# Expert stage: a register-addressed tile read in place, fewer copies, and a fourth landing region

### Which function is being tuned?

```python
def _moe_sublayer(x, ...):
    ht = _rms(x, ffn_norm_g).reshape(T, D)
    g_prob = jax.nn.softmax(ht @ w_router_group + b_router_group, axis=-1)
    p_group, g_sel = lax.top_k(g_prob, 1)
    e_logit = (ht @ w_router_expert + b_router_expert).reshape(T, 4, 4)[jnp.arange(T), g_sel[:, 0]]
    top_val, top_idx = lax.top_k(e_logit, 2)
    w_top = jax.nn.softmax(top_val, axis=-1) * p_group
    combine = ...                      # (T, 16), zero but for the two chosen experts
    for e in range(16):
        hid = jax.nn.silu(ht @ w_expert_gate[e]) * (ht @ w_expert_up[e])
        y = y + combine[:, e:e + 1] * (hid @ w_expert_down[e])
    return x + y.reshape(B, S, D)
```

### Which lines change?

- Every group of four lanes (a block, eight in all) now holds one lane read straight from the unit at an address from a register of TensorE, two static lanes, and one copied tile; block 7 has one lane of the first kind and three static ones. So 8 tiles of a unit are read by a register, 7 are copied (VectorE 4, ScalarE 3).
- The copies live in seven kept tiles, and E_DYN becomes a third region of 32 KB. The split region beside the sorted rows serves unit 3 alone, and the other units go round three regions.
- A region is free when TensorE has used the whole unit and the copies are made; TensorE waits for all eight pieces of a unit before its first block.
- The order of the experts (E_ORD) is computed before the 0/1 matrices, four values are loaded by one call, and VectorE's first copies stand between the two halves of the matrices.

```diff
     def region_of(u):
-        return u % 3
+        return u if u < 4 else (u - 4) % 3
     def on_side(u):
-        return u < 16 and region_of(u) == 2
+        return u == 3
...
-        if u < 3:
-            return [(("full", ("no", 7)), None, ("full", ("out", "nsa", 15)))[u]]
-        return [("e_static", u - 3), ("e_copied", u - 3), *(["gu_done"] if u == 17 else [])]
+        if u < 4:
+            return [("full", ("no", 7) if u == 0 else ("out", "nsa", 15))]
+        return [(name, u - 4 if u < 7 else u - 3) for name in ("e_used", "e_copied")]
...
+            def know():
+                w.wait_ge(L.at("ord"))
+                if plan["ready"]:
+                    for j in (0, 8):
+                        values = nc.values_load_multi_w_load_instructions(
+                            E_ORD[0:1, j:j + 4], engines=[mybir.EngineType.PE], min_val=0, max_val=15)[1]
+                        experts.update(zip(range(j, j + 4), values))
+            def weights_of(u, b, lane):
+                if lane in (1, 2) or b == 7 and lane:
+                    return tile_of(u, 2 * b + min(lane, 2) - 1)
+                if lane == 3:
+                    return E_KEPT[b].rearrange("p (a n) -> p a n", a=2) if on_side(u) else E_KEPT[b]
+                if not experts:
+                    return tile_of(u, 0)
+                return landing(u, bass.DynSlice(experts[straight(b)], 1)).rearrange(
+                    "p j a n -> p (j a) n" if on_side(u) else "p j n -> p (j n)")
+            def up(u, blocks):
+                for b in blocks:
+                    if b == 7:
+                        ps = bank(7, ("e_last", u))
+                    else:
+                        ps = bank(b, ("e_gu", b)) if u == 0 else place[("e_gu", b)]
+                    w.wait_ge(L.at(*pieces(u), ("e_xs", b // 4, u)))
+                    if b < 7:
+                        w.wait_ge(L.at(("e_dyn", u, b)))
+                    for lane in range(4):
+                        out = ps[32 * lane:32 * lane + 32, :]
...
+                        m = e.matmul(out, sorted_rows(b // 4, u, 4 * (b % 4) + lane), weights_of(u, b, lane),
+                                     start=u == 0 or b == 7, stop=u == 15 or b == 7)
...
+                    if b == (6 if u else 7):
+                        names += [("e_used", u), *(["gu_done"] if u == 15 else [])]
+                    m.then_inc(*L.up(mm_done, *names))
...
             counts()
             pick(0, 0, 4)
             pick(1, 0, 5)
+            know()
+            up(0, range(4))
             pick(0, 1, 6)
-            static_up(0, range(4))
             pick(1, 1, 7)
-            for g in range(4):
-                dynamic_up(0, g)
+            up(0, range(4, 8))
             for u in range(1, 16):
-                static_up(u, range(1))
+                up(u, range(1))
                 if u < 15:
                     pick(u + 1, 0, 7)
-                static_up(u, range(1, 4))
-                for g in (3, 0, 1):
-                    dynamic_up(u, g)
+                up(u, (1, 2, 3, 7, 4, 5))
                 if u < 15:
                     pick(u + 1, 1, 7)
-                dynamic_up(u, 2)
+                up(u, (6,))
```

More of the change, by code:

```diff
@@ L146, in _program @@
         "vc", "ks", "kw", "r_w", "moe")}
-    e_landed = [[sig(f"e{r}_{i}_landed", 16) for i in range(8)] for r in range(3)]
+    e_landed = [[sig(f"e{r}_{i}_landed", 16) for i in range(8)] for r in range(4)]
     xres_landed, last_stored = sig("xres_landed", 16), sig("last_stored", 16)
@@ L317, in _program, with straight, kept @@
     E_RES = E_XS[:, 1, 0:8, :].rearrange("p q (t n) -> p q t n", t=2)
-    E_ROUND = [flat.rearrange("p (j n) -> p j n", n=512) for flat in (AR[:, 0:8192], E_RING[:])] + [E_XS[:, 0]]
+    E_ROUND = [flat.rearrange("p (j n) -> p j n", n=512) for flat in (AR[:, 0:8192], E_RING[:], E_DYN[:])]
     E_SIDE = E_XS[:, :, :, 256:512].rearrange("p a c n -> p c a n")
-    N_DYN = 15
+    E_KEPT = [AR[:, 10240 + 512 * i:10752 + 512 * i] for i in range(6)] + [E_HID[:, 2560:3072]]
+    E_LINE = MOD[:].rearrange("p l k v -> p (l k v)")[:, 0:256]
+    def straight(b):
+        return b + 4 * (b // 4)
+    def kept(b):
+        return 4 + straight(b)
     def region_of(u):
-        return u % 3
+        return u if u < 4 else (u - 4) % 3
     def on_side(u):
-        return u < 16 and region_of(u) == 2
+        return u == 3
     def landing(u, experts):
@@ L1419, in counts @@
                     *L.up(mm_done, ("full", ("cnt",))))
-                keep_warm(bank(6, ("idle",)), 24)
+                keep_warm(bank(6, ("idle",)), 18)
                 del held[6]
@@ L1424, in pick @@
                 ps = bank(b, ("pk", c, half))
-                w.wait_ge(L.at(("P", half), ("rowl", c)))
-                for n, (x, tb) in enumerate(itertools.product((HH_, HL_), range(2))):
+                w.wait_ge(L.at(("rowl", c)))
+                for n, (tb, x) in enumerate(itertools.product(range(2), (HH_, HL_))):
+                    w.wait_ge(L.at(("P", half, tb)))
                     m = e.matmul(ps[:], x[:, c, 128 * tb:128 * tb + 128], E_P[tb][:, 512 * half:512 * half + 512],
@@ L1441, in late @@
                 m.then_inc(*L.up(mm_done, ("full", ("e_late", half))))
[L1443 to L1449, removed]
+            experts = {}
@@ L1450, in static_up @@
                         if on_side(u):
                             out = out.rearrange("p (a n) -> p a n", a=2)
[L1452 to L1472, removed]
@@ new lines, in up @@
+                        m = e.matmul(out, sorted_rows(b // 4, u, 4 * (b % 4) + lane), weights_of(u, b, lane),
+                                     start=u == 0 or b == 7, stop=u == 15 or b == 7)
+                    names = [("dyn_used", u, b)]
+                    if b == 7:
+                        names.append(("full", ("e_last", u)))
+                    elif u == 15:
+                        names.append(("full", ("e_gu", b)))
+                    if b == 3:
+                        names.append(("e_rows", u))
@@ L1484, in down @@
                 ps = bank((2, 3, 0, 1, 4, 5)[(8 * q + b) % 6], ("slots_out", q, b))
-                half, g = divmod(b, 4)
-                w.wait_ge(L.at(("e_hs", half), *(pieces(u, (2 * g, 2 * g + 1)) if half == 0 else
-                                               [("e_dyn", u, j) for j in range(4 * g, min(4 * g + 4, N_DYN))])))
+                w.wait_ge(L.at(("e_hs", b // 4), *pieces(u)))
+                if b < 7:
+                    w.wait_ge(L.at(("e_dyn", u, b)))
                 for k in range(2):
                     for l in range(4):
[L1490 to L1495, removed]
+                        source = weights_of(u, b, l)
                         m = e.matmul(ps[32 * l:32 * l + 32, 0:256], E_HT[:, k, 128 * b + 32 * l:128 * b + 32 * l + 32],
                                      source[:, 256 * k:256 * k + 256], start=k == 0, stop=k == 1)
[L1498 to L1502, removed]
+                names = [("full", ("slots_out", q, b)), ("dyn_used", u, b), *([("e_used", u)] if b == 7 else [])]
                 m.then_inc(*L.up(mm_done, *names))
@@ L2341, in rows_in @@
                 if c >= 4:
-                    w.wait_ge(L.at(("e_static", c - 4)))
+                    w.wait_ge(L.at(("e_rows", c - 4)))
                 e.activation(E_HID[:, 512 * (c % 4):512 * (c % 4) + 512], place[("pk", c, 0)][:], ACT.Copy,
@@ L2353, in moe, with know, copies @@
             experts = {}
-            def know(j):
+            def know(first, n):
                 w.wait_ge(L.at("ord"))
[L2357 to L2362, removed]
+                if plan["ready"]:
+                    values = nc.values_load_multi_w_load_instructions(
+                        E_ORD[0:1, first:first + n], engines=[mybir.EngineType.Activation], min_val=0, max_val=15)[1]
+                    experts.update(zip(range(first, first + n), values))
+            def copies(u, blocks):
+                for b in blocks:
+                    w.wait_ge(L.at(*pieces(u), *([("dyn_used", u - 1, b)] if u else [("full", ("out", "nsa", 15))])))
+                    out, source = E_KEPT[b], tile_of(u, 0)
                     if plan["ready"]:
-                        source = landing(u, bass.DynSlice(experts[j], 1)).rearrange(
+                        source = landing(u, bass.DynSlice(experts[kept(b)], 1)).rearrange(
                             "p j a n -> p (j a) n" if on_side(u) else "p j n -> p (j n)")
@@ L2368, in copies @@
                     e.activation(out, source, ACT.Copy, scale=1.0).then_inc(
-                        *L.up(act_done, ("e_dyn", u, j), ("e_copied", u)))
+                        *L.up(act_done, ("e_dyn", u, b), ("e_copied", u)))
             def tanh(b):
@@ L2387, in high_out @@
                     *L.up(act_done, ("out_high", q, b)))
[L2389 to L2392, removed]
             rows_in(0)
-            for j in (8, 9, 10):
-                know(j)
-            copies(0, (8, 9, 10))
```

(75 more changed lines are left out.)

### What does the profiler show before the change?

The page is one execution under the profiler, slowest core; times in us unless marked ns, Lnnn a source line. Parts: engine busy times, 40 slices in busy tenths (PEclk is TensorE's granted clock), DMA queues, the critical chain, the costliest instruction groups (busy, mean ns, idle before and its releaser), DMA issues.

```text
span 2975.3 us, 44333 instructions
## 1 busy us (share of the span) xinstructions
PE 2911.8 (98%) x17290; PEld 2350.6 (79%) x17290; DVE 2067.0 (69%) x3926; ACT 1255.1 (42%) x2344; POOL 101.2 (3%) x188
## 2 busy tenths in 40 slices
PE   8999999999999999989999999999999999999989
PEld 6777778888888888878888888888888888885346
DVE  4576876778778875667667886677675678765555
ACT  4322323434442444352235555455444445543344
POOL 0000000000000000000000000000010120000000
PEclk9999999999999999999999999999999999999999
DMA  9777784345455554537636773645666443487997
GB/s 374 280 267 284 271 283 150 127 156 186 166 172 177 186 178 160 189 123 273 235 122 209 258 243 133 208 144 181 201 231 218 140 166 125 153 308 260 386 393 313
DMA packets 205489, 641.74 MB, mean 216 GB/s; under 512 B 21488, under 2 KB 52576, under 8 KB 205280
## 3 DMA queue, kind: packets, MB, share of 16 engines
q1 hardware_dynamic: 144368, 423.44, 40.8%
q10 hardware_dynamic: 58032, 207.12, 20.4%
q0 software_dynamic: 2880, 8.35, 0.9%
HBM read 624.15 MB, written 12.58 MB: 214 GB/s over the span
## 4 chain that ended last, share of the span: by engine, by line
PE 85%; DVE 7%; ACT 3%; DMA 2%; issue 1%; SPq 0%; DVEq 0%; POOL 0%; ACTq 0%; POOLq 0%
PE PS L520 15%; PE PS L516 11%; PE PS L518 9%; PE PS L519 9%; PE PS L652 7%; PE PS L654 7%; PE PS L653 7%; PE PS L815 2%; DVE WL L2465 2%; PE PS L1496 2%; PE PS L1465 1%; PE PS L1452 1%; DMA E_RING<-e_w 1%; PE PS L1146 1%; DVE AR L2445 1%
## 5 line engine op out<-in xcount | busy, mean ns | idle before, releaser
L520 PE MATMUL PS<-HT,WL 128*128 128x256 f32 (+1 forms) x2928 | 950.6, 325 | 0.0
L2465 DVE TENSOR_TENSOR WL<-WR,WH 128x1024 fp32r<-128x1024 f32 (+1 forms) x566 | 681.1, 1211 | 340.4 <-ACT WH L1598 339.4
L1598 ACT ACTIVATE WH<-WR 128x1024 fp32r<-128x1024 f32 (+1 forms) x566 | 586.5, 1047 | 625.0 <-PE PS L520 384.4
L520 PEld LDWEIGHTS PS<-HT,WL 128*128 128x128 f32 x2928 | 552.0, 189 | 47.3
L516 PE MATMUL PS<-HT,WH 128*128 128x512 f32 x1584 | 565.1, 400 | 9.3 <-DVE WL L2465 6.1
L518 PE MATMUL PS<-HT,WH 128*128 128x512 f32 (+1 forms) x1344 | 512.8, 382 | 7.9 <-DVE HT L2445 2.4
L519 PE MATMUL PS<-HT,WH 128*128 128x512 f32 (+1 forms) x1344 | 507.6, 378 | 0.0
L652 PE MATMUL PS<-WH,HT 128*128 128x512 f32 x1016 | 401.0, 395 | 3.5 <-DVE HT L2445 2.5
L654 PE MATMUL PS<-WH,HT 128*128 128x512 f32 x1016 | 396.4, 390 | 0.0
L653 PE MATMUL PS<-WL,HT 128*128 128x512 f32 x1016 | 395.7, 389 | 0.0
L516 PEld LDWEIGHTS PS<-HT,WH 128*128 128x128 f32 x1584 | 297.4, 188 | 89.8 <-issue 13.6
(11 more groups left out here) (483 smaller groups left out, 3563.8 us busy)
## 6 DMA issues: line engine op xcount, KB each, us to landing
WR<-ada_w SPq DMA_DIRECT2D x264, 512.0 KB, 4.5
WR<-m_vo ACTq DMA_DIRECT2D x64, 512.0 KB, 4.4
WR<-a_qz ACTq DMA_DIRECT2D x64, 512.0 KB, 4.9
WR<-n_m SPq DMA_DIRECT2D x64, 512.0 KB, 4.4
AR<-e_w SPq DMA_DIRECT2D x64, 512.0 KB, 10.0
E_RING<-e_w SPq DMA_DIRECT2D x64, 512.0 KB, 13.8
E_XS<-e_w SPq DMA_DIRECT2D x64, 512.0 KB, 9.9
AR<-ada_p ACTq DMA_DIRECT2D x56, 512.0 KB, 6.5
```

What stands on the lines that cost most here:

```text
L520: return e.matmul(ps[:, 0:b - a], wl, HH_[:, c, a:b], start=False, stop=c == last)
L1598: e.activation(part_of(WH, s), place_of(plan["slot"][p])[:, 0:width(s)], ACT.Copy, scale=1.0).then_inc(*L.up(hi_done, ("hi", s)))
L2465: e.tensor_tensor(part_of(WL, s), place_of(plan["slot"][plan["split"][s]])[:, 0:width(s)], part_of(WH, s).bitcast(F32), ALU.subtract).then ...
```

### How fast was the old version?

| | us |
|---|---|
| median of 3 runs | 2979.72 |
| profiled execution, its own time | 2977.09 |
| span of its trace | 2975.3 |
| TensorE (PE) busy | 2911.8 (98%) |
| VectorE (DVE) busy | 2067.0 (69%) |
| ScalarE (ACT) busy | 1255.1 (42%) |
| expert stage, from the end of the last mixer to the end | about 275 |

### What was predicted before the run?

The expert stage was taken as bound closely by both the load queue and TensorE. 6 us of data waits plus 3 us in the second layer, less 1 us for register loads, gave 8 to 9 us less: 2971 us, range 2958 to 2988.

### What happened to the run time?

The kernel now needs 0.58% more time.

The kernel after took 2994.36 us (median of 5 runs, 2994.08 to 2996.29) beside 2978.8 us before: a ratio of 1.0058, 95% interval [1.0044, 1.0071]. It is slower by about 15.6 us, where 2971 us were forecast. The profiled execution of after took 2996.29 us with a span of 2994.3 us.

What follows compares the result with a forecast made beforehand.

Steps and rivals of the forecast that it cites:

- the term of about 6 us for TensorE's own pace: Hidden layer: at 9.42 us a unit, unit 15 would end about 2866, not 2872.2; these 6 us of data waits should go.
- The strongest way to the other side: Expert stage: 256 register-address matmuls each hold up TensorE by 0.06 us, 15 us in all, giving 2986; slower overall got 0.22.
- The queue: Weight loads: 407 GB/s with 2 KB rows against 358 with halves; with a fourth region it should stay ahead of TensorE.
- a pause at unit 7: Hidden layer: some gain returns as the queue pauses, unit 7's region being held until TensorE has used it; no size given.
- The start: Ahead of unit 0: 1 us taken off the gain for the loads of registers.
- Between the layers and in the rounds: Second layer, where TensorE alone sets the end: 3 us gained for waits and copies between the layers, 7 instead of 15.

### Why was the prediction wrong?

**The main cause.** The kernel after is slower because VectorE's copies of the next unit stand behind its sorting copy (and some side work) in VectorE's program, and TensorE now needs one of these copies for the first block of each unit. With the four copies put ahead of the sorting copy, and nothing else changed, the kernel took 2977.69 us, against 2994.36 us after and 2978.18 us before in the same comparison. The 14 units from unit 1 to unit 15 went from 152.1 to 136.2 us with it (138.4 before the change). The Trainium skill (DVE: scalar operands, raw-bit mode, write accounting and state across instructions, section 5, Flops that outlive an instruction) says that VectorE's queue is one in-order queue; the trace agrees, as the copies run at 2741.50, directly behind the sorting copy at 2740.83 that waited 2.13 us for TensorE, though the loads of that unit had been issued by 2708.6.

**The step that failed** was the term of about 6 us for TensorE's own pace: the prediction took it that a unit takes TensorE 9.42 us, so that only waits for data can be gained or lost. That pace was measured on a program whose unit began with 16 static lanes, 0.86 + 2.71 us of matmuls that need no copy. The change mixed the lanes, so that a copied tile stands in the first block; of the cover only the last block of the unit before was left, about 0.9 us. The prediction counted the copies (7 in place of 15) and not their place in VectorE's order. The units then came at 9.9 to 10.0 us as a rule, and at 10.4 to 13.9 where side work stood in the way too. TensorE waited for these copies 10.7 us in 14 units. Most of what else the units lost goes with the clock: the slow steps of units 6 and 7 took 1.4 and 2.9 us longer than at full clock (in unit 7, where the granted clock fell to 0.50, three steps took 10.4 us in place of 7.5). With the copies first the clock stayed at 1.00 through the 14 units. With only the side work moved behind the copies the kernel took 2983.85 us, and the units 143.1 us.

**The strongest way to the other side** named in the prediction, register addresses that hold up each matmul by 0.06 us, is refuted, though its time (2986) lay nearer. With fixed addresses in their place the kernel took 2994.5 us, and six blocks take 5.29 us at full clock in each of the kernels. The range, 2958 to 2988, did not reach 2994.36, since it held no term for a new wait between engines.

**The queue** did what was forecast as long as the waits on VectorE lasted: 404 GB/s in a window of after where the units land in 2 KB rows (397 on average from 2815 to 2885), and a pause at unit 7 (busy share 0.02 from 2765 to 2770). It gave nothing, because the waits on VectorE had taken TensorE off the path of the data. With the copies first, units 1 to 14 took 136.2 us against 138.4 before, 2.2 us gained, and to the end of unit 15, where the 6 us were counted, it was 143.3 against 147.5: 4.2 gained. The pace of 9.42 us over 14 units is 131.9, and both kernels also hold two groups of small matmuls behind units 5 and 6 (about 1.9 us each, 2783.40 to 2785.35 in the trace of after) that the 6 us had counted as waits for data. Nor does the queue stay ahead then: TensorE takes 9.39 us for a unit, and at the 410 GB/s of that trace from 2815 to 2860 a unit of 4.19 MB takes 10.2, so that the copies of units 14 and 15 waited 2.16 and 2.52 us for the landing.

**The start** was mis-sized: 1 us was taken for loading registers, and the stretch up to unit 1 grew by 4.0 us (26.6 to 30.6). TensorE idled 2.33 us before unit 0 while its eight values were loaded, and ran the first 32 instructions in 5.34 us in place of 3.64 at a granted clock of 0.66. With the copies first and the loads also moved ahead of the selections the idle time moved with them, and no time was won (2975.87 us against 2977.69 with the copies first alone, inside the scatter). The slow clock is not the price of the loads as such: with only the side work moved behind the copies TensorE idled the same 2.33 us there and ran these 32 instructions in 3.64 us. What decides it stays open.

**Between the layers and in the rounds** 3 us were forecast. Between the layers nothing came (27.1 to 27.2): the first down product now needs a copy too, and TensorE idled 4.60 us for it. In the rounds 2.3 us came (85.2 to 82.8). Starting from the kernel with the copies first, putting the copies of unit 16 ahead of all work between the layers cost as much as it won (2979.5 us), since that unit lands late and the copies waited 4.39 us for it. Between the two halves of that work they shortened the stretch from unit 15 to the second round from 27.0 to 22.4 us, but from there to the end it took 87.4 us in place of 82.8, since the fourth round waited for its unit to land and ran at a slow clock (8.70 us in place of 7.04); the kernel took 2975.62 us. That last wait was seen in the trace and not tested. The trace narrows it: from 2815 to 2950 every 5 us had a DMA share of at least 1.02, so the loads ran without a gap ahead of it, and an earlier pause (share 0.12 from 2760 to 2765), while a region was held until TensorE had used it, had put them back. Whether the rate or that pause is what to mend stays open.

So the forecast gain did not come even with the order mended. With the copies first the stage took 275.1 us against 277.3 before: 2.4 lost up to unit 1 (29.0 against 26.6), 2.2 gained in the 14 units, nothing between the layers (27.0) and 2.4 gained in the rounds; of these 2.2 the medians show 0.5 (2977.69 and 2978.18 us, inside the scatter).

### What carries over to other kernels?

Before a pace is carried over from a trace, see what covers the waits inside it. Work that needs no other engine at the head of a step is such cover, and a change that mixes dependent work into the head removes it, even if there is less of the dependent work. For each new operand, find the producing instruction in its engine's program and read what stands ahead of it there: an early input does not help if the instruction ahead waits for the consumer itself.

### What did the runs show of the hardware that was not expected?

Matmuls at a register's address cost nothing that these runs show: 2994.36 us with, 2994.5 us without, and six blocks of 5.29 us either way. The addresses are worked out once for each region and kept, as this view of line 1487 shows, with none of these instructions behind unit 3 (the register instructions of TensorE's queue from unit 1 to unit 15: count, ns min/median/max, first and last start):

```profile
L1487 PEldq ALU_OP  x16: 32/32/42, 2732.1 to 2748.7; - x16
L1487 PEldq FUSED_REGOPS  x8: 46/46/46, 2752.0 to 2758.7; - x8
```

What costs is to bring the values into the registers. VectorE idled 1.24 us for four values in one call, 0.31 us each, and ScalarE 1.34 us before its copies with three values in one call, though the profile puts that wait down to VectorE. In the kernel before ScalarE idled 0.93 us for three single loads, the same 0.31 each, and VectorE 2.80 us for its last six, 0.47 each. So one call for several values is not clearly cheaper than single ones. On TensorE the eight values took 2.3 us behind the selections.

The clock after such an idle time is not the same in each trace of the same program: behind 2.33 us of idle TensorE ran the first 32 instructions of unit 0 in 5.34 us in the trace of after, and in 3.64 us in that of the kernel with only the side work moved, whose program is the same up to there.
